# Forming the weight sums of a seven-product up projection: VectorE additions replaced by accumulating transfers

**Profiler page.** How to read it: one execution, slowest core, us unless ns; L and a number is a source line. 1 busy time by engine, 2 the same in 40 slices (tenths; PEclk the granted TensorE clock), 3 DMA queues, 4 the chain that set the end, 5 groups by cost and what they waited for, 6 DMA issues and landing times. The chain is left out here.

```text
span 2446.9 us, 44615 instructions
## 1 busy us (share of the span) xinstructions
PE 2378.6 (97%) x18773; PEld 2345.7 (96%) x18773; DVE 1516.8 (62%) x1855; ACT 936.5 (38%) x1491; POOL 361.6 (15%) x335
## 2 busy tenths in 40 slices
PE   8999999999999996999999999999999899999997
PEld 8999999999999985899999999999999899999997
DVE  6823645546422577788888888888888522333226
ACT  7422222223222354555554555555455311221114
POOL 0010101010111022122222222222222100000004
PEclk9999999999999998999999999999999999999999
DMA  7332424232622222533343333334443622422232
GB/s 288 103 125 78 118 81 127 78 117 84 228 87 87 87 87 108 149 112 107 108 118 118 118 107 112 106 108 116 118 118 123 256 87 89 171 87 87 88 93 92
DMA packets 88673, 285.59 MB, mean 117 GB/s; under 512 B 15672, under 2 KB 20104, under 8 KB 86432
## 3 DMA queue, kind: packets, MB, share of 16 engines
q1 hardware_dynamic: 82224, 248.12, 32.5%
q0 software_dynamic: 6112, 34.62, 3.9%
q10 hardware_dynamic: 144, 0.05, 0.0%
HBM read 257.23 MB, written 25.52 MB: 116 GB/s over the span
## 5 line engine op out<-in xcount | busy, mean ns | idle before, releaser
L1714 PE MATMUL ps_out<-parts,w_hi 128*128 128x272 f32 x2448 | 468.3, 291 | 12.7 <-ACT w_hi L1144 9.7
L1767 PE MATMUL ps_out<-d_part,w_hi 128*128 128x272 f32 x2560 | 427.9, 290 | 10.8 <-DVE d_part L2397 7.6
L1370 PE MATMUL ps_out<-a_hi,w_hi 128*128 128x272 f32 x1952 | 407.3, 290 | 0.9 <-DVE w_lo L1823 0.9
L1370 PE MATMUL ps_out<-a_lo,w_hi 128*128 128x272 f32 x1952 | 404.6, 289 | 0.0
L1370 PE MATMUL ps_out<-a_hi,w_lo 128*128 128x272 f32 x1952 | 404.6, 289 | 0.0
L1714 PEld LDWEIGHTS ps_out<-parts,w_hi 128*128 128x128 f32 x2448 | 383.9, 189 | 18.9 <-ACT w_hi L1144 9.9
L1767 PEld LDWEIGHTS ps_out<-d_part,w_hi 128*128 128x128 f32 x2560 | 362.9, 189 | 11.4 <-issue 8.0
L1714 PE MATMUL ps_out<-parts,w_lo 128*128 128x272 f32 x1224 | 354.1, 289 | 0.0
L1714 PE MATMUL ps_a<-parts,w_hi 128*128 128x272 f32 x1680 | 322.7, 292 | 3.2 <-DVE w_lo L2280 3.2
L2389 DVE TENSOR_TENSOR w_lo<-w_raw,w_hi 128x1024 fp32r<-128x1024 f32 x84 | 102.9, 1225 | 338.3 <-ACT w_hi L1239 338.3
L1370 PEld LDWEIGHTS ps_out<-a_hi,w_hi 128*128 128x128 f32 x1952 | 306.2, 188 | 5.0 <-issue 4.1
(11 more groups left out here) (428 smaller groups left out, 3600.2 us busy)
## 6 DMA issues: line engine op xcount, KB each, us to landing
w_raw<-in_wall SPq DMA_DIRECT2D x322, 512.0 KB, 4.0
raw_far<-in_wall SPq DMA_DIRECT2D x84, 512.0 KB, 4.1
hidden<-cv SPq DMA_DIRECT2D x43, 256.0 KB, 4.2
d_in<-hidden SPq DMA_DIRECT2D x10, 1088.0 KB, 8.6
x_t<-in_x SPq DMA_DIRECT2D x4, 1088.0 KB, 8.9
x_t<-in_x POOLq DMA_DIRECT2D x4, 1088.0 KB, 10.5
x_mid<-x_t POOLq DMA_DIRECT2D x2, 2176.0 KB, 6.9
x_t<-x_mid POOLq DMA_DIRECT2D x4, 1088.0 KB, 15.1
```

Of the source, the lines that this page charges most:

```text
L1370: ins_ = nc.tensor.matmul(out_bank(o, k)[:, 0:n[1]][:, ::-1], w, a[:, c, m:m + n[1]][:, ::-1], start=first and t == 0, stop=last and t == 2)
L1714: mm = nc.tensor.matmul(out[:, ::-1], w, t[:, a, k, :][:, ::-1], start=fresh and k == 0 and j == 0, stop=k == KH - 1 and j == 2, skip_grou ...
L1767: mm = nc.tensor.matmul(down_view(j)[:, k, :][:, ::-1], w, half(h[:, a, :], k)[:, ::-1], start=d == units[0] and b == 0 and t == 0, stop=d ...
```

**Old kernel.**

- median of 3 runs: 2449.25 us (2446.9 to 2449.73)
- profiled execution: time, span: 2448.46 us, 2446.9 us
- busy share of the span: PE, DVE, ACT, POOL: 97%, 62%, 38%, 15%
- hardware_dynamic queue (issued by SP): 248.12 MB, 32.5% of 16 engines
- software_dynamic queue (issued by POOL): 34.62 MB, 3.9% of 16 engines

**Task.**

```python
def conv_ffn(hn, w_up, w_fconv, w_down, prefix):
    up = hn @ w_up                                   # [544, 2048] @ [2048, 11008]
    up_c, state = causal_dwconv(up, prefix, w_fconv)
    g, u = jnp.split(up_c, 2, axis=-1)
    return (jax.nn.silu(g) * u) @ w_down, state
...
x = x + conv_ffn(rms_norm(x, norm_ffn), w_up, w_fconv, w_down, ...)
```

**Patch.** The four VectorE additions of each step and the buffer `pair_sum` are gone. GpSimd issues four transfers per step that add a weight block from HBM onto a buffer in SBUF. Buffer B is loaded with 21, accumulates 22 (for NT1), is copied by a transfer to C, and is later loaded again with 22 (for T4); C accumulates 11 (NT2) and then 12 (B22); A is loaded with 11 and accumulates 21 (T3) once B11 has been split. A step so has four plain loads, one copy from SBUF to SBUF and four accumulating transfers of 512 KB each, in place of four plain loads. GpSimd's transfers stand in its program order among its other work.

```diff
-            return {P_B11: raw[:, R_A11, :], P_NT1: pair_sum[:, :], P_NT2: raw[:, R_A11, :], P_B21: raw[:, R_A12, :],
-                    P_T3: raw[:, R_A21, :], P_B22: raw[:, R_A12, :], P_T4: raw[:, R_A22, :]}[i]
+            at_slot = {P_B11: R_A, P_NT1: R_B, P_NT2: R_C, P_B21: R_D, P_T3: R_A, P_B22: R_C, P_T4: R_B}
+            return raw[:, at_slot[i], :]
...
# SyncE
+            def first_sum_again(q):
+                sp.wait_ge(sum1, 16 * (q + 1))
+                sp.dma_start(raw_set(q)[:, R_C, :], raw_set(q)[:, R_B, :]).then_inc((far_in if q % 2 else landed)[R_C], 16)
+            def last_quarter(q):
+                sp.wait_ge(part_lo, NPROD * q + P_NT1 + 1)
+                sp.wait_ge((far_in if q % 2 else landed)[R_C], part_landed(q, R_C))
+                quarter(q, R_B, "22")
+            def first_quarters(q):
+                quarter(q, R_A, "11")
+                quarter(q, R_B, "21")
+                quarter(q, R_D, "12")
             sp.wait_ge(lo_ready, U_FFN)
-            for r in range(RING):
-                quarter(0, r)
+            first_quarters(0)
+            first_sum_again(0)
             sp.wait_ge(x_kept[1], 16)
             sp.wait_ge(late_lo, 2 + KH)
-            for r in range(RING):
-                quarter(1, r)
+            first_quarters(1)
             for q in range(JF):
+                if q + 1 < JF:
+                    last_quarter(q)
+                    if q > 0:
+                        sp.wait_ge(part_lo, NPROD * (q - 1) + P_B22 + 1)
+                    first_sum_again(q + 1)
                 if q + 2 < JF:
-                    sp.wait_ge(part_lo, NPROD * q + P_NT2 + 1)
-                    sp.wait_ge(sum4, q + 1)
-                    quarter(q + 2, R_A11)
+                    sp.wait_ge(part_lo, NPROD * q + P_B21 + 1)
+                    quarter(q + 2, R_D, "12")
                     sp.wait_ge(part_lo, NPROD * q + P_T3 + 1)
-                    quarter(q + 2, R_A21)
-                    sp.wait_ge(part_lo, NPROD * q + P_B22 + 1)
-                    quarter(q + 2, R_A12)
+                    quarter(q + 2, R_A, "11")
                     sp.wait_ge(part_lo, NPROD * q + P_T4 + 1)
-                    quarter(q + 2, R_A22)
+                    quarter(q + 2, R_B, "21")
...
# GpSimd
+            def add(q, r, n, done):
+                pool.dma_start(raw_set(q)[:, r, :], quarter_wall(q, n), accum_op=ALU.add).then_inc(done, 16)
+            def sum_1(q):
+                pool.wait_ge((far_in if q % 2 else landed)[R_B], part_landed(q, R_B))
+                pool.wait_ge(sum1, 16 * q)
+                add(q, R_B, "22", sum1)
+            def sum_2(q):
+                pool.wait_ge((far_in if q % 2 else landed)[R_C], part_landed(q, R_C))
+                pool.wait_ge(sum2, 16 * q)
+                add(q, R_C, "11", sum2)
+            def sum_3(q):
+                pool.wait_ge(part_lo, NPROD * q + P_B11 + 1)
+                pool.wait_ge(sum3, 16 * q)
+                add(q, R_A, "21", sum3)
+            def sum_4(q):
+                pool.wait_ge(part_lo, NPROD * q + P_NT2 + 1)
+                pool.wait_ge(sum4, 16 * q)
+                add(q, R_C, "12", sum4)
             pool.wait_ge(ssq, S_FFN)
             for k in range(KD):
+                if k == KD - 2:
+                    sum_1(0)
...
             pool.dma_start(x_mid[:, KH:KD, :], x_t[:, KH:KD, :]).then_inc(x_kept[1], 16)
+            sum_2(0)
             pool.wait_ge(late_lo, 2)
             pool.dma_start(f_state[:, :, 0:2 * NB], ins["ffn_st"]).then_inc(fs_in, 16)
             pool.dma_start(f_taps[:, :, :], ins["w_fconv"]).then_inc(fs_in, 16)
+            sum_3(0)
+            sum_1(1)
+            sum_4(0)
+            sum_2(1)
             pool.wait_ge(rstd_ready, S_FFN + 1)
             for q in range(1, JF + 1):
+                if q < JF:
+                    sum_3(q)
+                    if q + 1 < JF:
+                        sum_1(q + 1)
+                    sum_4(q)
+                    scale(q - 1, 0)
+                    if q + 1 < JF:
+                        sum_2(q + 1)
+                    scale(q - 1, 1)
...
# VectorE: add_1 to add_4 and all their calls are removed; those of the first step were
                 if m == 12:
                     part_split(0)
-                    add_1(0)
-                if m == 13:
-                    add_3(0)
-                if m == 14:
-                    add_2(0)
```

More of the change, by code:

```diff
@@ L76 @@
 PART_SLOT = (2, 0, 1)
-R_A11, R_A21, R_A22, R_A12 = range(4)
+R_A, R_B, R_C, R_D = range(4)
+B_LOADS = 2
 DOWN = [(0, 1), (2,), (3, 4)]
@@ L323, in build @@
         c_out_t = [at("c_gate", R_SQA, [P, T]), at("c_up", R_WH + (RING - 1) * UNIT_B, [P, T])]
-        pair_sum = at("pair_sum", R_WL + (RING - 1) * UNIT_B, [P, UB * P])
         split_x = Place(at, [(R_MKV, R_SQT)])
@@ L527, in part_slot, with part_landed @@
             return PART_SLOT[n % 3]
-        def part_landed(q, r):
-            return 16 * (q // 2 + 1 + (0 if q % 2 else LANDED[r]))
+        def part_landed(q, r, second=False):
+            each = B_LOADS if r == R_B else 1
+            return 16 * (each * (q // 2) + 1 + second + (0 if q % 2 else LANDED[r]))
         def raw_set(q):
@@ L549, in raw_of, with quarter_wall @@
             raw = raw_set(q)
-            return {P_B11: raw[:, R_A11, :], P_NT1: pair_sum[:, :], P_NT2: raw[:, R_A11, :], P_B21: raw[:, R_A12, :],
-                    P_T3: raw[:, R_A21, :], P_B22: raw[:, R_A12, :], P_T4: raw[:, R_A22, :]}[i]
+            at_slot = {P_B11: R_A, P_NT1: R_B, P_NT2: R_C, P_B21: R_D, P_T3: R_A, P_B22: R_C, P_T4: R_B}
+            return raw[:, at_slot[i], :]
+        def quarter_wall(q, n):
+            return wall[U_FFN + (q // GRP) * FU + 4 * (q % GRP) + {"11": 0, "12": 1, "21": 2, "22": 3}[n]]
         def down_wall(d):
@@ L626, in _, with quarter @@
                 sp.dma_start(w_raw[:, n % RING, :], wall[n]).then_inc(landed[n % RING], 16)
[L628 to L631, removed]
+            def quarter(q, r, n):
+                sp.dma_start(raw_set(q)[:, r, :], quarter_wall(q, n)).then_inc((far_in if q % 2 else landed)[r], 16)
+            def first_sum_again(q):
[5 more added lines that the diff above has]
+                quarter(q, R_B, "22")
             def keep_hidden(c):
@@ L668, in _ @@
             end = NPROD * (JF - 1)
+            last_quarter(JF - 1)
             sp.wait_ge(product, end + P_B11 + 1)
             hidden_block(0)
-            sp.wait_ge(part_lo, end + P_NT2 + 1)
-            sp.wait_ge(sum4, JF)
-            down_unit(0)
+            sp.wait_ge(part_lo, end + P_B21 + 1)
+            down_unit(3)
             sp.wait_ge(product, end + P_NT1 + 1)
@@ L676, in _ @@
             sp.wait_ge(part_lo, end + P_T3 + 1)
-            down_unit(1)
+            down_unit(0)
             sp.wait_ge(product, end + P_NT2 + 1)
@@ L683, in _ @@
             sp.wait_ge(part_lo, end + P_T4 + 1)
+            down_unit(1)
             down_unit(2)
-            down_unit(3)
             hidden_block(4)
@@ L856, in _ @@
                         pool.dma_start(x_t[:, 4 * n:4 * n + 4, :], x_mid[:, 4 * n:4 * n + 4, :]).then_inc(x_back[n], 16)
-                scale(q - 1, 0)
-                scale(q - 1, 1)
+                    scale(q - 1, 0)
+                    scale(q - 1, 1)
             pool.wait_ge(st_done, JF)
@@ L1139, in part_split @@
                 if i in (P_B11, P_B21, P_T4):
-                    r = {P_B11: R_A11, P_B21: R_A12, P_T4: R_A22}[i]
-                    act.wait_ge((far_in if q % 2 else landed)[r], part_landed(q, r))
+                    r = {P_B11: R_A, P_B21: R_D, P_T4: R_B}[i]
+                    act.wait_ge((far_in if q % 2 else landed)[r], part_landed(q, r, second=i == P_T4))
                 else:
-                    act.wait_ge({P_NT1: sum1, P_NT2: sum2, P_T3: sum3, P_B22: sum4}[i], q + 1)
+                    act.wait_ge({P_NT1: sum1, P_NT2: sum2, P_T3: sum3, P_B22: sum4}[i], 16 * (q + 1))
                 nc.scalar.activation(w_hi[:, s, :], raw_of(n), ACT.Copy).then_inc(part_hi, 1)
@@ L1229, in down_split @@
                 s = d % RING
-                act.wait_ge(landed[s], 16 * (LANDED[s] + (JF + 1) // 2 + d // RING + 1))
+                act.wait_ge(landed[s], 16 * (LANDED[s] + (B_LOADS if s == R_B else 1) * ((JF + 1) // 2) + d // RING + 1))
                 if d >= N_DOWN + RING:
@@ L2280, in part_split @@
                 tt(w_lo[:, s, :], raw_of(n), w_hi[:, s, :], ALU.subtract).then_inc(part_lo, 1)
[L2282 to L2317, removed]
             dve.wait_ge(stored, 32)
@@ L2403, in _ @@
             part_split(3)
-            add_4(0)
             for k in range(KH):
@@ L2416, in _ @@
             join_22(0)
-            add_1(1)
-            add_3(1)
             part_split(7)
-            add_2(1)
             part_split(8)
@@ L2429, in _ @@
                 part_split(n + 2)
-                add_4(q)
                 convolve(c, 1, u_conv)
@@ L2436, in _ @@
                 join_22(q)
```

(4 more changed lines are left out.)

**Effect.** The edit cost 16.5% of the run time.

The kernel takes 2852.35 us (2846.93 to 2854.62), against 2448.07 us (2446.33 to 2449.73) before on the same chip: ratio 1.165, 95% interval 1.163 to 1.1667, 404 us slower.

The account below looks back on a forecast made before the run. TensorE was taken to bound the steady up projection; 2449 us plus 14 + 3.5 of entry delay against 3.5 of gain gave about 2463 us, between 2446 and 2560; faster 0.14, within 0.2% 0.16, slower 0.70.

Parts of the forecast that it names:

- the steady state holds: Steady up projection: load, accumulate, copy, accumulate ends before its product at landings of 4.0 or even 8 us; no cost.
- The entry: First step: T3's accumulation stands behind the state's load, T3 near 999 in place of 984.6, B22 some 3 us; 14 + 3.5 delay.
- The gain at the entry: Entry, where TensorE idles: leaving out three additions between the residual additions it waits for gives back about 3.5 us.
- The steady stage cannot become faster: Steady up projection: TensorE is busy 100 of 100 us, so freeing VectorE of four additions of about 1.2 us gains nothing.
- DMA as the limit: All 43 steps: five transfers, four at double cost, would add about 0.8 to a DMA share of 0.41.

**Why the prediction was wrong.**

**The main cause.** Of the 404 us, 392 come from the order of GpSimd's program. The change put the up scaling of the last step behind the issue of an accumulation that waits for the copy from B to C. GpSimd waits there, the scaling with it. ScalarE's snapshot, its copy of a product's sum into the buffer that the scaling reads, waits for the scaling; T3's split stands behind the snapshot, and only T4's split frees B for the load with which the next copy begins. This circle takes 30.7 us where seven products take 21.3. Issued in another order, scalings first, the same transfers ran in 2460.3 us, 392 us less; with two statements exchanged in 2491.2 us. The price of the transfers counts through the circle: in the order of the change, with plain loads in place of the accumulations (the sums left out), the kernel took 2660.0 us, 192 less. That price sets how long the circle is; the order makes the circle.

**By stage, from the two traces.** Up to the first matmul of the second step 21.2 us are lost (997.9 to 1019.1 us); in the 42 further steps 378.6 us (899.2 to 1277.8 us, 9.0 us a step); behind the last matmul of the up projection 6.4 us (549.8 to 556.2 us). Together 406.2 us, the difference of the spans. The 42 further steps, before and after (stretch, length, busy us of PE, PEld, DVE, ACT and POOL with counts, TensorE's clock, DMA share, GB/s):

```profile
997.90:1897.10 899.20, 899.20 (x7056) 889.32 (x7057) 785.78 (x842) 468.91 (x842) 229.06 (x173) 1.00 0.38 113
1019.10:2296.90 1277.80, 1009.40 (x7057) 984.98 (x7056) 556.64 (x671) 455.79 (x842) 271.17 (x336) 0.89 0.69 165
```

Of the 9.0 us a step, 6.4 are TensorE's idle time and 2.6 its clock: at a mean granted clock of 0.89 it is busy for 24.0 us in a step (1009.4 / 42) where it was for 21.4 us at 1.00. The clock has two levels, 1.2 and 2.4 GHz, and the mean fell where 6.4 us of idle time came into each step; with the scalings ahead that idle time and the lower clock are gone together.

**The step that failed.** The prediction said that with landings of 4.0 or even 8 us the chain load, accumulate, copy, accumulate ends before its product, and the steady state holds. The landing was inside that bound, 7.5 us, and with the scalings ahead the steady state did hold. The step that failed is this "the steady state holds", put at no cost: the loss there was 378.6 us. The prediction followed only the data from transfer to transfer. The diff puts one scaling between two of GpSimd's waits and one behind them, and in GpSimd's program a wait held what stood behind it: the issue at 1523.9 us had stood 7.3 us for the copy, and the scaling came at 1524.5 us, after it. The Trainium skill, page "TensorE: Matmul & The Clock Gate", table at its head, gives GpSimd's queue as a strict FIFO; the trace agrees, with that scaling right behind that issue.

**The entry.** Predicted were 14 us, T3 near 999 us and B22 some 3 us after it (3.5 us in the sum). The kernel after:

```profile
996.50 0.88 POOL L859 DMA_DIRECT2D raw_far<-in_wall  x1 [12.72 <-DMA raw_far<-in_wall]
997.05 1.21 POOL L859 DMA_DIRECT2D w_raw<-in_wall  x1
...
1000.17 1.06 ACT L1209 ACTIVATE w_hi<-w_raw 128x1024 fp32r<-128x1024 f32 x1 [19.62 <-DMA w_raw<-in_wall]
...
1006.17 1.06 ACT L1209 ACTIVATE w_hi<-w_raw 128x1024 fp32r<-128x1024 f32 x1 [2.64 <-DMA w_raw<-in_wall]
...
1007.57 0.82 PE L1779 MATMUL ps_out<-parts,w_hi 128*128 128x272 f32 x2 [21.77 <-ACT c_gate L1238]
```

The mechanism, an accumulation behind the state's load, was seen: T3's split waited 19.6 us and came at 1000.2 us. But T3 also needs a snapshot that stands behind B22's split in ScalarE's program, and so it waited for both accumulations, until 1007.6 us, 23 us later than before; at the first matmul of the second step 21.2 us were lost. B22's accumulation, too, stood behind a wait in GpSimd's program: it was issued at 997.05 us, right behind an issue for the second step that had stood 12.7 us for its plain load. That the state's load alone is the reason holds only in part: with the scalings ahead and both accumulations issued before the state's load, T3 came at 985.9 us, but the time fell by 3.6 us only, from 2460.3 to 2456.6 us. Loads of 512 KB issued beside the state's load were used 14 to 15 us after issue in both these kernels, and the DMA engines were at a share of 1.04 there while they moved 159 GB/s (986 to 994 us of the kernel after); in the steady stage with the scalings ahead a share of 0.98 moved 239 GB/s. Which of the transfers in flight held the others no run shows.

**The gain at the entry.** 3.5 us were put for three additions. The first matmul of the up projection came 3.0 us earlier, at 954.8 in place of 957.85 us; in the five other kernels that begin the same way it came at 953.1 to 956.2 us, a gain of 1.7 to 4.7 us.

**"The steady stage cannot become faster."** This was read from TensorE being busy 100 of 100 us, and it was wrong by 0.3 us a step: with the scalings ahead 42 steps took 885.0 us in place of 899.2. Ends of matmuls are modelled, so a busy 100 can hide short waits; the count in the stretch (787 against 801) and the weight load's share (98.80 against 100.00) show them. What held the old step back by 0.3 us no run shows.

**The exit was not foreseen.** The down projection's second block now goes into the buffer that T4 uses, and is loaded only after T4's split; TensorE stands idle 13.3 us early in the down projection, where it was 7.6 us before.

**DMA as the limit.** Feared was that the five transfers, four at double cost, would add about 0.8 to a DMA share of 0.41. Double the cost of a plain load is what an accumulation measured: the software queue's share over that of before gives (20.9% of 2853.1 - 3.9% of 2446.9) / 172 = 2.9 us of all 16 engines for one, and 1.5 us for a plain load in the kernel with plain loads. But nine such loads are 13 us of a step of 21.3, 0.6 and not 0.8, and 0.6 is what came: with the scalings ahead the share over the 42 steps was 0.97, against 0.38 before. So the limit stayed just out of reach. At 0.98 accumulations landed in 7.5 us, no later than at 0.69; the plain loads between 1100 and 1850 us landed in a median of 5.4 us against 4.1 before, which did not show in TensorE's pace. The Trainium skill, page "Collectives: The Full Stack", section "The bandwidth ceiling: the fold count and why AG ≠ RS ≠ AR", gives two source reads for each addition as the reason why a ReduceScatter runs at half the rate of an AllGather; the ratio of 2.9 to 1.5 here fits the same reason, which itself no run here shows.

**Near the forecast by luck.** The kernel with the scalings ahead, at 2460.3 us, comes within 3 us of the 2463 forecast for the change. By its trace this is chance: 22.7 us lost up to the second step in place of 14, 14.2 us won in the steady steps in place of none, and 6.5 us lost behind them that were not forecast.

**What to carry to other kernels.**

When a transfer with a wait is put into an engine's program, list what stands behind it there and who waits for that: here two scalings of some 2 us each, held by a wait, cost 392 us. If a step grows while no engine and no queue is full, look for a circle of waits and add up its links; if the sum is the step, cut the circle at the cheapest link, which may be one exchange of two statements. And count matmuls per stretch beside the busy share before calling TensorE full.

**What the runs showed of the hardware.**

- An accumulating transfer of 512 KB from HBM into SBUF landed in a median of 7.3 to 7.6 us, a plain one from the same queue in 4.9 to 5.0, one from SP's queue in 4.0 to 5.3; GpSimd spent 0.86 us issuing an accumulation, 0.53 to 0.59 on a plain load.
- At a DMA share of 0.98 accumulations landed no later (7.5 us) than at 0.69 (7.6 us).
- Loads of 512 KB issued beside a load of 688 KB of convolution state were used 14 to 15 us after issue; the median of SP's loads over the whole kernel was 4.2 to 4.4.
- VectorE's low split took 2.17 us where it ran beside a scaling of GpSimd, and 1.22 us alone (with the scalings ahead, at 1503.15 and 1500.55 us).
